# The final residual of a decoder layer by identity matmuls on TensorE instead of GpSimd, with the reload of the residual waited for at the end and one table set for Ln and Exp

**Profile.** How to read it: one execution, slowest core, us unless ns; L and a number is a source line. 1 busy time by engine, 2 the same in 40 slices (tenths; PEclk the granted TensorE clock), 3 DMA queues, 4 the chain that set the end, 5 groups by cost and what they waited for, 6 DMA issues and landing times.

```text
span 1219.1 us, 25889 instructions
## 1 busy us (share of the span) xinstructions
PE 1165.0 (96%) x9165; PEld 1120.7 (92%) x9165; DVE 816.8 (67%) x1543; ACT 541.1 (44%) x769; POOL 63.9 (5%) x70
## 2 busy tenths in 40 slices
PE   8989999999899899999999999999999899999992
PEld 7879999767698699999999999999999899999992
DVE  4775798776357977777777777777776444444444
ACT  7343333333235755445455544545454243333431
POOL 4700000000000400000000000000000000000002
PEclk9999999899899999999999999999999999999997
DMA  8878879655864365555555555555556666666641
GB/s 304 319 247 262 252 240 310 213 189 175 275 239 155 108 202 184 165 188 171 187 167 180 176 169 187 170 187 167 183 175 196 207 177 180 181 177 186 177 138 71
DMA packets 81080, 238.76 MB, mean 196 GB/s; under 512 B 9440, under 2 KB 28992, under 8 KB 78704
## 3 DMA queue, kind: packets, MB, share of 16 engines
q1 hardware_dynamic: 75152, 225.40, 57.9%
q10 hardware_dynamic: 4480, 9.01, 2.1%
q0 software_dynamic: 1408, 3.84, 0.9%
HBM read 231.64 MB, written 24.16 MB: 210 GB/s over the span
## 4 chain that ended last, share of the span: by engine, by line
PE 85%; DVE 6%; DMA 3%; SPq 3%; issue 1%; ACT 1%; DVEq 0%; POOL 0%; ACTq 0%; POOLq 0%
PE bank L1409 27%; PE bank L1410 27%; PE bank L1412 27%; DMA raw<-in_w_in 1%; DMA cache_ring<-vscr 1%; DVE part L1281 1%; DVE lo L423 1%; DMA x<-xscr 1%; PE bank L1586 1%; PE bank L1621 1%; SPq L466 1%; SPq L465 1%; SPq L464 0%; DVE h_lo L1286 0%; DVE short L1177 0%
## 5 line engine op out<-in xcount | busy, mean ns | idle before, releaser
L1409 PE MATMUL bank<-h_hi,hi 128*128 128x266 f32 (+1 forms) x2096 | 605.7, 289 | 1.5 <-DVE lo L423 1.5
L1412 PE MATMUL bank<-h_hi,lo 128*128 128x266 f32 (+1 forms) x2096 | 604.4, 288 | 0.0
L1410 PE MATMUL bank<-h_lo,hi 128*128 128x266 f32 (+1 forms) x2096 | 603.5, 288 | 0.0
L423 DVE TENSOR_TENSOR lo<-raw,hi 128x1024 fp32r<-128x1024 f32 (+2 forms) x362 | 431.5, 1199 | 212.9 <-ACT hi L415 189.9
L415 ACT ACTIVATE hi<-raw 128x1024 fp32r<-128x1024 f32 (+2 forms) x362 | 373.6, 1034 | 310.2 <-PE bank L1412 287.4
L1409 PEld LDWEIGHTS bank<-h_hi,hi 128*128 128x128 f32 x2096 | 399.0, 190 | 6.6 <-issue 4.4
L1410 PEld LDWEIGHTS bank<-h_lo,hi 128*128 128x128 f32 x2096 | 397.5, 190 | 0.1
L1412 PEld LDWEIGHTS bank<-h_hi,lo 128*128 128x128 f32 x2096 | 397.1, 189 | 0.0
L1409 PE MATMUL bank<-g_hi,hi 128*128 128x264 f32 x704 | 200.3, 285 | 5.0 <-DVE lo L423 5.0
L1410 PE MATMUL bank<-g_lo,hi 128*128 128x264 f32 x704 | 201.2, 286 | 0.0
L1412 PE MATMUL bank<-g_hi,lo 128*128 128x264 f32 x704 | 200.3, 284 | 0.0
(11 more groups left out here) (256 smaller groups left out, 651.0 us busy)
## 6 DMA issues: line engine op xcount, KB each, us to landing
raw<-in_w_up SPq DMA_DIRECT2D x176, 512.0 KB, 3.6
raw<-in_w_in SPq DMA_DIRECT2D x56, 512.0 KB, 5.2
raw<-in_w_down SPq DMA_DIRECT2D x64, 448.0 KB, 3.4
raw<-in_w_o SPq DMA_DIRECT2D x32, 512.0 KB, 4.5
raw<-in_w_down SPq DMA_DIRECT2D x32, 512.0 KB, 3.6
kscr<-in_cache_k SPq DMA_DIRECT2D x64, 128.0 KB
vscr<-in_cache_v SPq DMA_DIRECT2D x64, 128.0 KB
mixed<-kscr SPq DMA_DIRECT2D x8, 512.0 KB, 7.0
```

The source lines that it names most:

```text
L423: ops.tensor_tensor(lo[:, s, 0:width], raw[:, s, 0:width], hi[:, s, 0:width].bitcast(F32), ALU.subtract).then_inc(done, 1)
L1409: mm(out, w_hi, x_hi[:, k, first:], start=(opens and done == 0), stop=False)
L1410: mm(out, w_hi, x_lo[:, k, first:], start=False, stop=False)
L1412: last = mm(out, w_lo, x_hi[:, k, first:], start=False, stop=(closes and done == total))
```

**Timings so far.**

- time, median of 3 (lowest to highest): 1219.74 us (1218.87 to 1219.9)
- time of the profiled execution: 1220.88 us
- its span in the profile: 1219.1 us
- TensorE (PE) busy: 1165.0 us, 96% of the span
- VectorE (DVE) busy: 816.8 us, 67%
- ScalarE (ACT) busy: 541.1 us, 44%
- GpSimd (POOL) busy: 63.9 us, 5%
- mean granted clock of TensorE: 0.979 of full
- ACT_TABLE_LOAD on ScalarE: 10, of 1.283 us each: four at L649, four at L652, one at L624, one at L821

**Computes.**

```python
def _rmsnorm(x, g):
    y = xf * lax.rsqrt(jnp.mean(xf * xf, axis=-1, keepdims=True) + RMS_EPS)
    return y * g

def _layer(x, ...):
    h = _rmsnorm(x, g_mix_pre)                                   # norm 1
    proj = h @ w_in                      # 2048 -> q, k, v, index, pooling inputs
    mix = concat([sparse_attention(proj), pool_mixer(proj)])
    x = x + _rmsnorm(mix @ w_o, g_mix_post)                      # norm 2
    f = conv_ffn(_rmsnorm(x, g_ffn_pre), w_up, w_down)           # norm 3, 2048 -> 2*5632 -> 2048
    x = x + _rmsnorm(f, g_ffn_post)                              # norm 4 and the last residual
    return x
```

**Patch.**

- The last residual of tiles 0 to 9 is summed in PSUM: TensorE multiplies x2 by an identity matrix into a bank (start), and later the scaled o2 into the same bank (stop). ScalarE copies the sum into o2, and SyncE stores it. Tiles 10 to 15 are scaled and added on VectorE. GpSimd takes no part in the tail.
- The last tile's square is not added to sumsq by VectorE; TensorE adds it in PSUM with a second matmul by ones. ScalarE squares the last tile as soon as its matmuls are done, and VectorE scales it afterwards.
- VectorE waits for the reload of x2 after the down projection, not before it.
- ScalarE loads one table set by name, natural_log_exp_and_others, at the start and again after the last Silu.

```diff
@@ -81,10 +81,12 @@
 T_WOA = T_WOP + 16
 T_UP = T_WOA + 16
 T_DOWN = T_UP + 2 * FT
-Y_PARTS = [(0, 2), (2, 5), (5, 8), (8, 11)]
-Y_POOL = [(11, 13), (13, 16)]
+Y_SUMS = [(0, 2), (2, 4), (4, 7), (7, 10)]
+Y_PARTS = [(10, 13), (13, 16)]
+SUM_BANKS = [2, 3, 4, 5, 6, 0, 1]
 X_PARTS = [0, 2, 4, 8, 12, 16]
 KEEP = 24
+ROOT_TABLES = "natural_log_exp_and_others"
 U0, K0, V0, Q0 = 0, 8, 10, 12
 
 
@@ -384,8 +386,9 @@
     o_ready = sem("o_ready")
     o_scaled = sem("o_scaled")
     xt_ready = sem("xt_ready")
-    y_pool = sem("y_pool")
-    o_scaled_pool = sem("o_scaled_pool")
+    y_prod_ready = sem("y_prod_ready")
+    y_sum_done = sem("y_sum_done")
+    y_act = sem("y_act")
     o_scaled_dve = sem("o_scaled_dve")
     rms_ready = sem("rms_ready")
     ln_ready = sem("ln_ready")
@@ -570,11 +573,13 @@
                 load_down(i, 0)
                 load_down(i, 1)
 
-            for done, n, (k0, k1) in ((y_ready, 1, Y_PARTS[0]), (y_ready, 2, Y_PARTS[1]), (y_pool, 1, Y_POOL[0]),
-                                      (y_ready, 3, Y_PARTS[2]), (y_ready, 4, Y_PARTS[3]), (y_pool, 2, Y_POOL[1])):
-                sp.wait_ge(done, n)
+            for k0, k1 in Y_SUMS:
+                sp.wait_ge(y_act, k1)
                 sp.dma_start(a["y"][:, k0:k1, :], o2[:, k0:k1, :]).then_inc(stored, 16)
-            sp.wait_ge(stored, 16 * (4 + len(Y_PARTS) + len(Y_POOL)))
+            for n, (k0, k1) in enumerate(Y_PARTS):
+                sp.wait_ge(y_ready, n + 1)
+                sp.dma_start(a["y"][:, k0:k1, :], o2[:, k0:k1, :]).then_inc(stored, 16)
+            sp.wait_ge(stored, 16 * (4 + len(Y_PARTS) + len(Y_SUMS)))
             sp.wait_ge(u_stored, 16)
             sp.wait_ge(copied, 32)
 
@@ -606,18 +611,13 @@
             for k in range(KM):
                 pool.wait_ge(o_scaled, k + 1)
                 nc.gpsimd.tensor_tensor(x1[:, k, L:], x1[:, k, L:], part[:, k, L:], ALU.add).then_inc(xt_ready, 1)
-            pool.wait_ge(rms_ready, 4)
-            for n, (k0, k1) in enumerate(Y_POOL):
-                scale_rms(nc.gpsimd, k0, k1).then_inc(o_scaled_pool, 1)
-            for n, (k0, k1) in enumerate(Y_POOL):
-                pool.wait_ge(o_scaled_pool, n + 1)
-                nc.gpsimd.tensor_tensor(o2[:, k0:k1, :], x2[:, k0:k1, :], o2[:, k0:k1, :], ALU.add).then_inc(y_pool, 1)
 
         @block.scalar
         def _(act_eng):
             ae = act_eng
             st = Steps(ae, act_step)
             ae.dma_start(par[:, 0:CWT], a["par"][:, 0:CWT]).then_inc(par_loaded, 16)
+            nc.scalar.preload_act_table_set(ROOT_TABLES)
             load_x(ae, 1)
             load_x(ae, 3)
             ae.wait_ge(idle_ready, 1)
@@ -840,7 +841,10 @@
                     if not (tail and t == 1 and j >= 2):
                         hi_chunk(ae, r, cj, down_width(cj))
                 n = 2 * i + t
-                ae.wait_ge(o_ready, KM + n + 1)
+                if tail and t == 1:
+                    ae.wait_ge(chunk_used, 4 * r + C_DOWN + 6 * (t + 1))
+                else:
+                    ae.wait_ge(o_ready, KM + n + 1)
                 ae.wait_ge(sq_used, 3 * KM + n - 2)
                 nc.scalar.activation(sq[:, t, N_META:], bank[(T_DOWN + t) % 2][:, N_META:T], ACT.Square).then_inc(sq_ready, 1)
 
@@ -850,6 +854,9 @@
             down_tile(3 * (KM // 2 - 1), KM // 2 - 1, 0, tail=True)
             down_tile(3 * (KM // 2 - 1), KM // 2 - 1, 1, tail=True)
             root(4, N_META)
+            for k in range(Y_SUMS[-1][1]):
+                ae.wait_ge(y_sum_done, k + 1)
+                nc.scalar.activation(o2[:, k, :], bank[SUM_BANKS[k % 7]][:, 0:TG], ACT.Copy).then_inc(y_act, 1)
 
         @block.vector
         def _(dve):
@@ -1357,8 +1364,6 @@
             ffn_pair(FT - 1, 1, last=True)
             gated(FT - 1, 1)
             st.link(nc.vector.memset(sumsq[:, :], 0.0))
-            dve.wait_ge(x2_loaded, 16)
-
             def down_out(i, t, r, tail=False):
                 for j in range(6):
                     cj = C_DOWN + RING + 6 * t + j
@@ -1366,27 +1371,32 @@
                         lo_chunk(dve, nc.vector, lo_dve, r, cj, down_width(cj))
                 n = 2 * i + t
                 dve.wait_ge(chunk_used, 4 * r + C_DOWN + 6 * (t + 1))
+                if tail and t == 1:
+                    dve.wait_ge(sq_ready, 4 * KM)
                 nc.vector.tensor_scalar(o2[:, bass.ds(n, 1), :], bank[(T_DOWN + t) % 2][:, N_META:T].unsqueeze(1),
                                         par[:, bass.ds(G4 + n, 1)], None, mul).then_inc(o_ready, 1)
-                dve.wait_ge(sq_ready, 3 * KM + n + 1)
-                nc.vector.tensor_tensor(sumsq[:, N_META:], sumsq[:, N_META:], sq[:, t, N_META:], ALU.add).then_inc(sq_used, 1)
-                dve.wait_ge(sq_used, 3 * KM + n)
+                if not (tail and t == 1):
+                    dve.wait_ge(sq_ready, 3 * KM + n + 1)
+                    nc.vector.tensor_tensor(sumsq[:, N_META:], sumsq[:, N_META:], sq[:, t, N_META:],
+                                            ALU.add).then_inc(sq_used, 1)
+                    dve.wait_ge(sq_used, 3 * KM + n)
 
             with dve.Fori(0, KM // 2 - 1) as i:
                 down_out(i, 0, 3 * i)
                 down_out(i, 1, 3 * i)
             down_out(KM // 2 - 1, 0, 3 * (KM // 2 - 1), tail=True)
             down_out(KM // 2 - 1, 1, 3 * (KM // 2 - 1), tail=True)
+            dve.wait_ge(o_ready, 2 * KM)
             inv_rms(4, N_META)
-
-            for n in range(len(Y_PARTS) + 1):
-                if n < len(Y_PARTS):
-                    scale_rms(nc.vector, *Y_PARTS[n]).then_inc(o_scaled_dve, 1)
-                if n:
-                    k0, k1 = Y_PARTS[n - 1]
-                    dve.wait_ge(o_scaled_dve, n)
-                    nc.vector.tensor_tensor(o2[:, k0:k1, :], x2[:, k0:k1, :], o2[:, k0:k1, :],
-                                            ALU.add).then_inc(y_ready, 1)
+            for k0, k1 in Y_SUMS:
+                scale_rms(nc.vector, k0, k1).then_inc(y_prod_ready, 1)
+            dve.wait_ge(x2_loaded, 16)
+            for k0, k1 in Y_PARTS:
+                scale_rms(nc.vector, k0, k1).then_inc(o_scaled_dve, 1)
+            for n, (k0, k1) in enumerate(Y_PARTS):
+                dve.wait_ge(o_scaled_dve, n + 1)
+                nc.vector.tensor_tensor(o2[:, k0:k1, :], x2[:, k0:k1, :], o2[:, k0:k1, :],
+                                        ALU.add).then_inc(y_ready, 1)
 
         @block.tensor
         def _(pe):
@@ -1738,7 +1748,30 @@
             with pe.Fori(1, KM // 2) as i:
                 down_tile(3 * i, i, 0)
                 down_tile(3 * i, i, 1)
-            total(4, 4 * KM - 1, N_META)
+            pe.wait_ge(sq_used, 4 * KM - 2)
+            mm(misc[:, N_META:T], con[:, ONE:ONE + P], sumsq[:, N_META:], start=True, stop=False)
+            ident = con[:, IDN:IDN + P]
+
+            def residual_in(k):
+
+                mm(bank[SUM_BANKS[k % 7]][:, 0:TG], ident, x2[:, k, :], start=True, stop=False)
+
+            pe.wait_ge(x2_loaded, 16)
+            residual_in(0)
+            pe.wait_ge(sq_ready, 4 * KM)
+            mm(misc[:, N_META:T], con[:, ONE:ONE + P], sq[:, 1, N_META:], start=False, stop=True).then_inc(sum_ready, 1)
+            for k in range(1, 5):
+                residual_in(k)
+            pe.wait_ge(o_ready, 2 * KM)
+            residual_in(5)
+            residual_in(6)
+            for n, (k0, k1) in enumerate(Y_SUMS):
+                pe.wait_ge(y_prod_ready, n + 1)
+                for k in range(k0, k1):
+                    if k >= 7:
+                        pe.wait_ge(y_act, k - 6)
+                        residual_in(k)
+                    mm(bank[SUM_BANKS[k % 7]][:, 0:TG], ident, o2[:, k, :], start=False, stop=True).then_inc(y_sum_done, 1)
     ctx.close()
 
 
```

**After the run.** Run time went down by 1.2%.

The changed kernel takes 1204.62 us (median of 4, 1202.33 to 1206.47) against 1219.82 us (median of 4) for the kernel before. The ratio is 0.9875, with a 95% interval of 0.9861 to 0.9889: faster by 1.25%, 15.2 us between the medians. The profiled execution took 1206.47 us.

A forecast was written before the change was run, and what follows sets the result against it. TensorE was taken to bound the kernel over the down projection, except where it starves. The terms 6.6 + 1.3 + 5.9 = 13.8 us, less a few tenths of contention, gave 1206.2 us, range 1203.8 to 1209.0.

The forecast's parts named there:

- three places: Where the change was to act: the reload of x2 (6.6 us), the second norm (1.3) and the tail (5.9).
- 5.0 us of standstill: Reload of x2 before the down projection: TensorE stands still 5.0 us behind VectorE's wait of 9.9 us.
- the second part: After the standstill at the reload: TensorE's granted clock stays near half until 953, costing about 1.6 us more.
- The allowance for contention: Down projection: the moved reload shares the DMA engines with weight chunks; a few tenths of a us allowed.
- nothing at norms 1 and 3: No gain there: the first norm hidden by full TensorE and DMA, the third by the first up tile.
- Square 0.5 us earlier: Tail: ScalarE's Square of the last tile starts 0.5 us earlier after the last matmul, which ends at 1196.9.
- two more matmuls: Tail: the sum of squares takes two more matmuls of 0.45 us before its last.
- the start of Ln: Tail: Ln starts at 1198.6 instead of 1199.2; Exp follows without its load, rms ready near 1201.1, not 1202.9.
- nine tiles to store: End of the tail: after 1208.3, nine tiles (1.2 MB) take 3.9 us, plus about 1.0 us to the end.
- the last three sums: Tail: the last three sums need 0.9 us each on TensorE from 1204.1, then a copy of 0.4: 1208.3.
- ten VectorE instructions: Tail: without GpSimd, VectorE's product of 792 elements takes 0.9 us, not 2.07; its ten instructions end near 1207.7.
- The strongest way to a slower time: Reload starves TensorE in the down loop, identity matmuls run at half clock: 1222.5 us; chance of slower 0.02.

**Why the prediction was right.**

The prediction was 1206.2 us (1203.8 to 1209.0), a gain of 13.8 us less a few tenths, from three places. Measured were 1204.62 us, 15.2 us less than before by the medians, and a span shorter by 14.5 us in the profiled executions. Below, "rms" stands for the moment when VectorE starts its first product with the inverse root of norm 4.

**Main cause: VectorE's wait for the reload of the residual, which starved TensorE (6.8 of the 14.5 us).** The prediction took 5.0 us of standstill and 1.6 us of slow clock after it, 6.6 us. The stretch that holds it got 6.82 us shorter. With the wait alone put back, TensorE again stood still for 5.6 us, its granted clock was 0.50 for some 4 us after, and the kernel took 1212.56 us against 1205.89 for the changed one on the same chip. With the wait put back and TensorE fed with zeros meanwhile, the clock stayed at 1.00, VectorE's wait was still 9.8 us (10.5 without the zeros), and the loss in that stretch fell from 7.7 to 5.4 us. Of these 2.3 us 0.7 is a shorter gap between useful matmuls, and 1.6 is left for the clock. So the second part really is the clock, half of 2.4 GHz after an idle stretch, and not weights that came late. The allowance for contention wasn't needed: a weight chunk did come 4.5 us late for ScalarE beside the reload, but TensorE had no wait at all, since a ring of four chunks, each 2.5 to 2.9 us of work for it, stood between.

**Norm 2 (1.27 us).** The forecast was 1.28 us, the table load between Ln and Exp, and nothing at norms 1 and 3. Measured were 1.27. That the loads of norm 1 were hidden is seen in the kernel before: they start at 29.58 and 31.39, and TensorE is busy without a gap from 25 to 40 (busy PE PEld DVE ACT POOL, clock, DMA share, GB/s):

```profile
30.00:35.00 5.00, 5.00 (x41) 4.91 (x41) 3.13 (x6) 3.08 (x4) 3.78 (x5) 1.00 0.95 317
```

Those of norm 3 were hidden too: with the automatic loads back, the stretch from Exp of norm 2 to the last down matmul took 797.32 us, against 797.42 without. The Trainium skill, page "ScalarE: Activation LUTs", section "Table sets: the hidden batching unit", says that ln and exp share one set and so need one load; that agrees once the set is loaded by name, while without the name every Ln and every Exp of this kernel had a load of its own, eight for four norms. Its section "What ACT_TABLE_LOAD costs" puts a load at about 1283 ns and a switch at about 2.66 us with a drain; the load agrees with the 1.283 us here, the switch doesn't: in the kernel before the next activation starts 1.29 us after the load began (391.45 to 392.74), and the measurement decides.

**From the last down matmul to rms (2.17 us, forecast 1.8).** The forecast had Square 0.5 us earlier, two more matmuls before the total is done, Ln with no load to wait for, and Exp right behind it. The order held. The term that was mis-sized is the start of Ln, set 0.3 us too late: Ln started 1.37 us after the last down matmul, not 1.7. Of the two more matmuls the one with sumsq ran beside Square (1188.56 and 1188.76), and leaving out the identity one shortened this stretch by 0.14 us only. With the automatic loads back, 1.64 of the 2.17 us were gone, so most of this part is the tables; the 0.5 us left fit the earlier square, but no run had that part of the edit alone.

**From rms to the end (4.14 us, forecast 4.1).** The forecast counted VectorE without GpSimd at 0.9 us for 792 elements, a last copy 7.2 us after rms, and then nine tiles to store in 3.9 us and 1.0 us to the end. Measured: 0.97 us (0.9 from one start to the next), last copy 7.24 us after rms, end 4.8 us later. That the copy came out right is in part luck. The forecast let the last three sums begin 3.0 us after rms and gave each 0.9 us and the copy 0.4, which makes 6.1 us and not the 7.2 that it wrote down. Each of these sums did take 0.9 us, but TensorE was busy with the seven sums before them until 4.1 us after rms, and this missing 1.1 us made up for the slip. By its own terms VectorE would have been last, 6.6 us after rms, and the forecast 0.6 us lower, still inside the range. It also spoke of ten VectorE instructions; there are eight, six products and two sums, and its 6.6 us fits eight (6.69 measured). What the prediction didn't separate is which part of the edit buys this. The old tail with GpSimd, all else as changed, took 16.17 us from rms to the end; VectorE alone 12.61; with the identity matmuls 12.05. So 3.56 us come from taking GpSimd away and 0.56 us from ten tiles through TensorE and ScalarE, 0.42 net of the 0.14 that the identity matmul costs ahead of rms. The next rows, of the kernel before, each instruction by itself, show how GpSimd and VectorE stood in each other's way:

```profile
1202.96 1.81 POOL L432 TENSOR_TENSOR o<-o,rms 128x528 f32<-128x528 f32 x1 [787.87 <-DVE rms L910]
1203.54 2.08 DVE L432 TENSOR_TENSOR o<-o,rms 128x792 f32<-128x792 f32 x1
1204.74 2.58 POOL L432 TENSOR_TENSOR o<-o,rms 128x792 f32<-128x792 f32 x1
1205.54 2.35 DVE L1388 TENSOR_TENSOR o<-x,o 128x528 f32<-128x528 f32 x1
1207.29 1.75 POOL L614 TENSOR_TENSOR o<-x,o 128x528 f32<-128x528 f32 x1
```

VectorE's product of 792 elements starts at 1203.54 while GpSimd is in an instruction that ends near 1204.8, and ends at 1205.62, about 0.9 us after it. VectorE's sum of 528 starts at 1205.54, GpSimd's instruction ends near 1207.3, VectorE's at 1207.89, 0.6 us later. Each time VectorE takes its own 0.6 to 0.9 us after the end of GpSimd's instruction. By the Trainium skill, page "SBUF — State Buffer", section "Who interferes with whom", a VectorE instruction with two SBUF inputs contends with a GpSimd instruction that reads SBUF, and the port pair that the two share is an exclusive lock; the trace agrees, with 2.07 us beside GpSimd and 0.97 us alone.

**What the prediction left out** is that the terms of the tail aren't independent. It let the identity matmuls run at full clock without asking what keeps it there. With the automatic table loads back, rms came 1.64 us later, TensorE stood idle for 2.2 us until the first product was there, the granted clock was 0.50 after that, and the stretch behind rms grew by 1.78 us more. The table set thus pays twice in the tail, 3.4 us, as long as the matmuls follow. This is seen in one profiled execution; the median rose by 3.2 us with the loads of all norms, less than the 4.7 us of that trace. The strongest way to a slower time, the reload starving TensorE beside the weights and matmuls at half clock, didn't occur: there was no such wait, and in the tail the clock was 1.00 up to the end of the matmuls.

That the median lies 1.6 us under the forecast is only partly these terms (14.5 against 13.8 us). The first 390 us vary by up to 5 us between profiled executions, in kernels that are the same there, so the last 1.6 us may be chance. The two traces compared here spent 390.9 us each on that stretch, so the 14.5 us are free of it.

**What to carry to other kernels.**

Put a wait for a transfer where its data is first read, above all on an engine that also feeds TensorE; price a standstill of TensorE as the idle time plus the half-clock stretch that follows (here 5.6 and about 1.8 us). Before moving VectorE's element-wise work to another engine, look at what it costs VectorE: five of 16 tiles on GpSimd made this tail 3.6 us longer than VectorE alone, while the identity matmuls, the largest part of this diff, brought 0.4 us net. Where Ln and Exp follow each other, load the one set that has both by name, and look in the trace for loads that are left.

**What the runs showed of the hardware.**

In one trace each, the clock fell after an idle stretch of 2.2 us in the tail of the run with automatic table loads (0.50 in 1197 to 1199), where 0.58 us of idle time in the changed kernel left it at 1.00; I hadn't expected so short a wait to double the time of the next matmuls. A table load doesn't hold back ScalarE's DMA issues: in the changed kernel the store of uplast is issued at 936.68, inside the load that runs from 936.42 to 937.70.
